# Layer 0's modulation in four blocks, and layer 1's linear-attention query for a window of 133 tokens

**Profile.** How to read it: one execution, slowest core, us unless ns; L and a number is a source line. 1 busy time by engine, 2 the same in 40 slices (tenths; PEclk the granted TensorE clock), 3 DMA queues, 4 the chain that set the end, 5 groups by cost and what they waited for, 6 DMA issues and landing times.

```text
span 820.7 us, 13457 instructions; the slowest of 8 cores (814.3 to 820.7 us)
## 1 busy us (share of the span) xinstructions
PE 763.9 (93%) x5567; PEld 623.8 (76%) x5567; DVE 381.9 (47%) x710; ACT 278.7 (34%) x493; POOL 149.8 (18%) x80
## 2 busy tenths in 40 slices
PE   2799999999999999999999989999999999999765
PEld 2466677777788877877779679999999997766543
DVE  2365672567776575877338954000013352333201
ACT  4143443458778238363424541000101211021001
POOL 2122144226551472224400000000000000000000
PEclk9899999999999999999999999999999999999998
DMA  8978731262410265111609999999984999999994
GB/s 232 318 228 250 230 97 41 69 184 86 142 69 36 103 199 211 52 52 53 230 1 286 339 346 325 322 307 344 299 291 155 310 341 336 340 322 340 337 341 169
DMA packets 35432, 179.17 MB, mean 218 GB/s; under 512 B 4998, under 2 KB 6156, under 8 KB 18732
## 3 DMA queue, kind: packets, MB, share of 16 engines
q1 hardware_dynamic: 31692, 165.70, 61.1%
q10 hardware_dynamic: 3680, 12.62, 5.1%
HBM read 178.04 MB, written 0.26 MB: 217 GB/s over the span
## 4 chain that ended last, share of the span: by engine, by line
PE 69%; DMA 14%; DVE 6%; SPq 4%; ACT 3%; issue 2%; POOL 1%; ACTq 0%; DVEq 0%; POOLq 0%
PE ps L1633 15%; PE ps L2203 8%; PE ps L1722 5%; PE ps L1724 5%; PE ps L2138 5%; PE ps L1723 5%; DMA ring<-ffn_in_stream 4%; DMA ring<-ffn_out_stream 4%; SPq L738 4%; PE ps L1474 3%; PE ps L1475 3%; PE ps L1476 3%; DMA gate_w<-w_ada 3%; DMA ada_w<-w_ada 2%; DMA raw_both<-layer_stream 2%
## 5 line engine op out<-in xcount | busy, mean ns | idle before, releaser
L1633 PE MATMUL ps<-hw,ring 128*128 128x130 f32 x1152 | 130.9, 275 | 0.2 <-DVE hw L2760 0.2
L1633 PEld LDWEIGHTS ps<-hw,ring 128*128 128x128 f32 x1152 | 130.0, 190 | 1.2 <-ACT rn L1336 0.8
L899 POOL TENSOR_TENSOR wl_both<-raw_both,wh_both 128x1024 fp32r<-128x1024 f32 x31 | 76.7, 2490 | 127.6 <-ACT wh_both L1128 70.8
L1722 PE MATMUL ps<-wh_both,xh 128*128 128x512 f32 x192 | 78.4, 408 | 1.3 <-ACT u_in L1109 0.7
L2203 PE MATMUL ps<-ring,h_own 128*64 128x256 f32 x608 | 72.4, 380 | 6.5 <-DMA ring<-ffn_in_stream 6.5
L1724 PE MATMUL ps<-wl_both,xh 128*128 128x512 f32 x192 | 75.1, 391 | 0.0
L1723 PE MATMUL ps<-wh_both,xl 128*128 128x512 f32 x192 | 74.9, 390 | 0.0
L877 POOL TENSOR_TENSOR wl_both<-raw_both,wh_both 128x1024 fp32r<-128x1024 f32 x20 | 49.7, 2510 | 110.1 <-ACT wh_both L959 106.0
L2203 PEld LDWEIGHTS ps<-ring,h_own 128*64 128x64 f32 x608 | 41.9, 137 | 22.8 <-DVE turned L2830 5.2
L1474 PE MATMUL ps<-xh,wh_both 128*128 128x512 f32 x128 | 52.8, 412 | 1.2 <-ACT q L1109 0.6
L2561 DVE SCALAR_TENSOR_TENSOR conv<-u_in,conv_w,conv 128x512 f32<-128x512 f32 x48 | 52.3, 1090 | 1.7
(11 more groups left out here) (378 smaller groups left out, 1299.8 us busy)
## 6 DMA issues: line engine op xcount, KB each, us to landing
ring<-ffn_in_stream SPq DMA_DIRECT2D x44, 1024.0 KB, 28.8
ring<-own_stream SPq DMA_DIRECT2D x28, 1024.0 KB, 12.9
raw_both<-layer_stream SPq DMA_DIRECT2D x26, 1024.0 KB, 9.1
ring<-mixer_stream SPq DMA_DIRECT2D x12, 1024.0 KB, 7.9
ring<-layer_stream SPq DMA_DIRECT2D x10, 1024.0 KB, 16.5
ring<-ffn_out_stream SPq DMA_DIRECT2D x10, 1024.0 KB, 32.6
ada_w<-w_ada SPq DMA_DIRECT2D x16, 512.0 KB, 16.1
ada_late<-w_ada ACTq DMA_DIRECT2D x16, 512.0 KB, 9.1
```

Source lines behind the costliest of these rows:

```text
L899: last = nc.gpsimd.tensor_tensor(wl_both[:, :, cols], raw_both[:, :, cols], wh_both[:, :, cols].bitcast(F32), ALU.subtract)
L1633: last = nc.tensor.matmul(ps[:, bank + t, 0:width], wt[:, at_:at_ + P], src(k), start=(k == 0), stop=(k == KT - 1))
L1722: nc.tensor.matmul(dst, xh[:, k, cols], wh_both[:, :, w], start=(k == 0), stop=False)
```

**Timings so far.**

| what | value |
|---|---|
| median of 3 runs | 819.65 us (818.43 to 826.55) |
| the profiled execution's own time | 822.43 us |
| its span, slowest core (5) | 820.7 us (cores: 814.3 to 820.7) |
| TensorE matmul busy | 763.9 us (93%) |
| VectorE, ScalarE, GpSimd busy | 381.9, 278.7, 149.8 us |
| chain that ended last | PE 69%, DMA 14%, DVE 6%, SP queue 4%, ACT 3% |
| HBM read | 178.04 MB |

**Reference program.**

```python
c_act = jax.nn.silu(c)
for l in range(DEPTH):                       # 2 layers
    mod = c_act @ w_ada[l] + b_ada[l]
    shift, scale, gate = jnp.split(mod, 3, axis=-1)
    h = rms_norm(x, norm_g[l]) * (1.0 + scale[:, None]) + shift[:, None]
    proj = h @ w_in[l]
    gq, gk, gv, glr, gz, dq, dk, dv, dz = split_columns(proj)   # gq: 256 columns
    gqkv = jax.nn.silu(causal_depthwise_conv(concatenate([gq, gk, gv]), conv_w[l]))  # 4 taps
    gq, gk, gv = jnp.split(gqkv, ...)
    o_gla = gla_branch(gq, gk, gv, glr, gz, ...)      # states over chunks of 64 tokens, read by gq
    o_diff = diff_branch(dq, dk, dv, dz, ...)
    x = x + gate[:, None] * (concatenate([o_gla, o_diff]) @ w_out[l])
# then: x + 0.5*swiglu, + hybrid mixer (a 3-tap convolution over tokens), + 0.5*swiglu, rms_norm
```

**Patch.** Layer 0: `ada_w` comes in four blocks of 256 columns of shift and of scale (`AW`); unit 1's weights are loaded behind the first block, and the rank weights ahead of all. With each block TensorE runs two feature steps of units 0 and 1 (four accumulators) and of the rank products. The stages that stood by index beside units 0 and 1 stand later in the list. Layer 1: the query unit leaves the list of units (`SKIPPED` is a place in the parity of the two buffers that nothing fills); its weights are the first load of the ring, issued between the loads of unit pairs, as are the next two ring loads. The window is picked with three more tokens before it (`WQ` = 133), normalized earlier, and the query is made from it by `feature_pair`, a convolution of 130 outputs and a silu; the picks of `gq` are gone.

```diff
+SKIPPED = L_UNITS + L_CONV - 1
+BACK = CONV_K - 1
+WQ = W + BACK
-L1_RAW = (tuple(range(L_CONV, L_CONV + L_Q)) + tuple(range(L_CONV + L_Q + L_K + L_V, L_CONV + L_Q + L_K + L_V + L_Z))
+L1_RAW = ((0,) + tuple(range(L_CONV, L_CONV + L_Q)) + tuple(range(L_CONV + L_Q + L_K + L_V, L_CONV + L_Q + L_K + L_V + L_Z))
...
 # layer_order
-    put(1, "gate_rows")
-    put(3, "lr")
-    put(3, "gate_turn")
+    put(7, "lr")
-    put(6, "gate")
-    put(7, "gate_ln")
-    put(11, "decay")
-    put(13, "decay_turn")
+    put(8, "gate")
+    put(9, "gate_ln")
+    put(12, "decay")
+    put(14, "decay_turn")
     for m in range(KT):
-        put(2 * m + 2, "conv", m)
+        put(max(2 * m + 2, 7), "conv", m)
...
-            if n == 4 + piece * 8 // 5:
+            if n == 8 + piece * 8 // 5:
                 order.append(("ada", piece))
...
 # second_order
-    parts = [("part", stage, j, p) for stage, n in (("conv", L_CONV), ("k", L_K), ("v", L_V))
-    after = {1: ["gate_rows"], 3: ["lr", "gate_turn"], 6: ["gate"], 7: ["gate_ln"], 5: ["window_x"],
-             10: ["window_norm"], 11: ["decay"], 13: ["decay_turn"], 26: ["k_norm"]}
+    parts = [("part", stage, j, p) for stage, n in (("conv", L_CONV - 1), ("k", L_K), ("v", L_V))
+    after = {1: ["gate_rows", "window_x"], 3: ["lr", "gate_turn"], 6: ["gate"], 7: ["gate_ln"],
+             8: ["window_norm"], 11: ["decay"], 13: ["decay_turn"], 22: ["k_norm"]}
-    for m in range(KT):
-        put(2 * m + 2, "conv", m)
+    for m in range(2, KT):
+        put(2 * m - 2, "conv", m)
+    put(12, "gq")
+    put(15, "gq_act")
...
 # SyncE
-            for b in range(2):
-                for j in range(TB):
+            sp.dma_start(wr_raw[:], ins["w_lr"]).then_inc(rank_in, 16)
+            for b in range(TB):
+                for half, ks in enumerate(K_HALVES):
                     for a in range(2):
-                        sp.dma_start(ada_w[b][:, 2 * j:2 * j + 2, a],
-                                     ins["w_ada"][0, 2 * j:2 * j + 2, :, a * D + b * S:a * D + b * S + S]
+                        sp.dma_start(ada_w[b][:, ks, a],
+                                     ins["w_ada"][0, ks, :, a * D + b * AW:a * D + b * AW + AW]
...
-            sp.dma_start(raw[1], ins["layer0_stream"][1]).then_inc(raw_landed[1], 16)
+                if b == 0:
+                    sp.dma_start(raw[1], ins["layer0_stream"][1]).then_inc(raw_landed[1], 16)
...
+                            if n == 1 and chunk + 2 * i == SKIPPED - 1:
+                                ring_load(0)
+                            elif n == 1 and chunk + 2 * i == SKIPPED + 1:
+                                ring_load(1)
+                                ring_load(2)
...
 # TensorE, layer 0's start
-                    ada_tile(0, 0)
-                    norm_spread(0)
-                    for j in range(1, TB):
-                        ada_tile(0, j)
-                    constant_products(3)
-                    ada_turn(0)
-                    constant_products(2)
-                    ada_tile(1, 0)
-                    constant_products(2)
-                    claim(0, unit0, 0)
-                    chunk_ready(0, unit0, 0)
-                    first_steps(*first, range(0, 1))
-                    ada_tile(1, 1)
-                    first_steps(*first, range(1, 3))
-                    ada_tile(1, 2)
-                    ada_tile(1, 3)
-                    first_steps(*first, range(3, 4), (0,))
-                    ada_turn(1)
-                    first_steps(*first, range(3, 4), (1,))
-                    constant_products(4)
-                    first_steps(*first, range(4, KT))
+                    norm_spread(0)
+                    constant_products(12, 0)
+                    for j in range(TB):
+                        ada_tile(0, j)
+                        constant_products(2, 0)
+                    ada_turn(0)
+                    constant_products(6, 0)
+                    for u in range(FIRST_UNITS):
+                        claim(0, unit0, u)
+                    chunk_ready(0, unit0, 0)
+                    for b in range(TB):
+                        ks = range(2 * b, 2 * b + 2)
+                        last_block = b == TB - 1
+                        for tiles in ((0,), (1,)) if last_block else ((0, 1),):
+                            first_steps(*first, ks, tiles)
+                        if b == 0:
+                            pe.wait_ge(lr_w, 1)
+                            rank_steps(0, ks)
+                            half_ready(0, unit0 + 1, 0, 0)
+                        first_steps(*first, ks, (0,), 1)
+                        if b == 0:
+                            half_ready(0, unit0 + 1, 0, 1)
+                        if not last_block:
+                            for j in range(TB):
+                                ada_tile(b + 1, j)
+                        first_steps(*first, ks[:1], (1,), 1)
+                        if not last_block:
+                            ada_turn(b + 1)
+                        first_steps(*first, ks[1:], (1,), 1)
+                        if b:
+                            rank_steps(0, ks)
...
+                    elif stage == "gq":
+                        feature_pair((whole_back, whole_back), lambda k: (w_h, k + 1))
...
 # VectorE
-                        select(xw[:], [(b, x_pad[:, :, b * P:b * P + W]) for b in range(TB)])
+                        select(xw, [(b, x_pad[:, :, b * P:b * P + W]) for b in range(TB)])
+                        select(xq[:, :, 0:BACK], [(b, x_pad[:, :, b * P - BACK:b * P]) for b in range(1, TB)])
...
+                    elif stage == "gq_act":
+                        dve.wait_ge(*pair_read(PAIR["gq"]))
+                        before_ = u_q[:, :, 0:BACK + 1]
+                        link(nc.vector.tensor_scalar(before_, before_, edge[:, 0:1], None, ALU.mult))
+                        for m in range(2):
+                            link(nc.vector.tensor_scalar(qg[:, m], u_q[:, m, 0:W], conv_w[:, 1, m, 0:1], None, ALU.mult))
+                        for j in range(1, CONV_K):
+                            for m in range(2):
+                                link(nc.vector.scalar_tensor_tensor(
+                                    out=qg[:, m], in0=u_q[:, m, j:j + W], scalar=conv_w[:, 1, m, j:j + 1],
+                                    in1=qg[:, m], op0=ALU.mult, op1=ALU.add))
+                        dve.sem_inc(picked, 1)
...
-            gq = conv[:, 0:2]
-            select(qg[:, :, 1:P + 1], [(b, gq[:, :, b * P:b * P + P]) for b in range(TB)])
-            select(qg[:, :, 0:1], [(b, gq[:, :, b * P - 1:b * P]) for b in range(1, TB)])
-            select(qg[:, :, W - 1:W], [(b, gq[:, :, b * P + P:b * P + P + 1]) for b in range(TB - 1)])
```

**After the run.** Change in run time: +1.6%.

| | before | after |
|---|---|---|
| time, median | 826.54 us of 5 runs (818.43 to 859.74) | 836.64 us of 5 runs (834.08 to 909.04) |
| after over before | | 1.0156 [1.01, 1.0213] |
| the profiled execution | 822.43 us, span 820.7 us | 836.64 us, span 834.9 us |

Run again beside the kernel before on another chip, the changed kernel took 839.88 us against 819.48, a ratio of 1.0235 [1.0216, 1.0254]. It is slower; the forecast was 805. The ratios leave the most disturbed runs out, so they aren't the quotients of the medians.

The account below looks back on a forecast made before the run. TensorE was taken to bound the kernel at both places, except at the very start, bound by the modulation weights. Gains of 8 + 9 = 17 us, less 2 for new waits, gave 805 us, range 796 to 816.

Parts of the forecast that it names:

- layer 0's start: Start of layer 0: blocks of two features let units 0, 1 and rank products run while weights land; gain 8 us.
- layer 1's query: Layer 1: the query unit's 48 products, 10.9 us, become 16 window products, 1.8 us; 9 us of TensorE gained.
- new waits: Whole kernel: 2 us taken off the 17 us gain for waits that the change adds.
- case for a slower kernel: Last block delayed to about 60 us, TensorE waiting 20 us in layer 1: about 830 us; chance of slower 0.05.
- The landing: Layer 0's start: the last modulation weights land at about 51 us, 47.4 before; unit 2 follows at about 61.5.
- the 8 us that the forecast gave a block: Layer 0's start: 28 products of 0.23 us, 16 short ones and a turn, against about 7 us for its 2 MB.
- counted no gain there: Layer 1: the window's norm, waiting for squares on ScalarE, now stands nearer the gate's chain; no gain counted.

**Why the prediction was wrong.**

The forecast was 805 us: 8 us from layer 0's start, 9 us from layer 1's query, 2 us back for new waits. The kernel took 836.64 us (ratio 1.0156 [1.01, 1.0213]), and 839.88 us (1.0235 [1.0216, 1.0254]) when it was run again on a second chip. Two things together made that: a pair of cores lost part of TensorE's clock, for which the forecast had no step, and on the other cores the gains that it added up didn't come. The forecast's case for a slower kernel, about 830 us, is near the measured time by chance: its last block did start at about 60 us, but for TensorE's own work and not for late weights, TensorE's wait in layer 1 was 4.2 to 5.8 us and not 20, and what set the time was the clock.

**The main cause of the slower time is the clock of a pair of cores.** In all 12 runs of the changed kernel at least two cores had a lowered mean clock (below 0.96, the others above 0.975) and ended last. In the two profiled ones a pair stood for about 150 us at a granted clock of 0.81; in the first of them core 6 ended at 834.9 us with a mean clock of 0.955, and the six cores with 0.986 or more at 812.5 to 818.9. From 100 to 180 us that core ran 366 matrix instructions, and one with the full clock 451. The kernel before shows the same fall, but in 8 of the 24 timed runs beside these kernels. In the first five runs of the kernel before, three of which took 826.5 us or more, the cores aren't on record. What brings it out is open. It isn't the denser start of layer 0 alone: with only layer 1's part of the change in the kernel it came in 8 of 10 runs, and in the profiled one of these at about 365 us. It isn't one place either: in one profile of the changed kernel it began at 40 us, in another at 366 us, and with the convolutions of layer 0 and the window's norm of layer 1 moved later it began at 330 and at 480 us. With those moved and the filler products taken out it came in 3 of 6 runs. That resumed work after an idle TensorE sets it off would fit the profile in which it follows TensorE's wait for the window's norm by some 10 us, but another core of that execution had the same wait and kept its clock, so this isn't shown.

**On cores that kept their clock the change gave next to nothing**: a median of 815.3 us beside 815.0 before on the second chip, and 816.8 in the first runs, where the one execution of the kernel before with its cores on record has 818.0. The 17 us went as follows.

- *Layer 0's start, 8 us forecast: the step that failed.* The forecast let the unit behind units 0 and 1 (unit 2) follow the last landing of modulation weights by 4 us and one block of products, at 61.5 us. The landing was forecast well: 51 us, where the last load was issued at 38.4 us and loads took 12 us at the median. But TensorE was not waiting for it. From the first feature step, at 34.4 us on core 0, to unit 2 at 71.3 it has 36.9 us of work in four blocks, 2.5 us of three short waits included, and none of these is for the modulation's weights. Even four blocks of the 8 us that the forecast gave a block would have ended at 66. A block takes 8.95 us: 28 products in 7.0 us, where 28 times 0.23 us had been counted, and the 16 short products (32 records) and the turn in 2.0. Before, five of the eight groups of modulation products ran ahead of the first step, between TensorE's waits for the weights; after, three of the four blocks' groups, 5.6 us, run behind it. What the blocks could take out was those waits, 5.3 to 8.5 us on the eight cores, less what their own order adds, and the forecast priced the gain by the landing instead. Unit 2 began at a median of 70.1 us in the second profile, for 69.4 before without the late tiles and gate products that the change puts behind it.
- *The filler, not in the forecast.* The change has 26 constant products ahead of the first step, which the diff shows, and they stand on TensorE's path. Without them the first step starts 4 us earlier and the cores that keep their clock end 3.5 to 5.0 us earlier (811.8 us for 815.3 and 816.8).
- *Order on VectorE in layer 0, against 2 us forecast for all new waits.* Convolutions moved to place 7 stand ahead of the gate's step on VectorE. On core 1 ScalarE waits 12.5 us for that step, the copy of a unit's result stands behind it in ScalarE's order, and TensorE waits 2.9 us for the accumulators and then runs at 0.57 of the clock for 4 us (87.5 to 91.5 us; 1.00 over 80 to 84). VectorE's convolution and its gate step on that core after:

```profile
79.22 2.33 DVE L2643 SCALAR_TENSOR_TENSOR conv<-u_in,conv_w,conv 128x512 f32<-128x512 f32 x3
81.46 1.22 DVE L2652 TENSOR_SCALAR log_a<-ps 128x1024 f32<-128x1024 f32 x1
```

then ScalarE:

```profile
82.71 1.03 ACT L1257 ACTIVATE k_sq<-ps 128x1024 f32<-128x1024 f32 x1 [12.48 <-DVE log_a L2652]
...
87.15 0.58 ACT L1146 ACTIVATE u_in<-ps 128x512 f32<-128x512 f32 x1
```

then TensorE, whose products are 0.43 us apart after the wait and 0.23 ahead of it:

```profile
87.78 0.55 PE L1522 MATMUL ps<-xh,wh_both 128*128 128x512 f32 x1 [2.94 <-ACT u_in L1146]
88.14 0.63 PE L1523 MATMUL ps<-xl,wh_both 128*128 128x512 f32 x1
88.56 0.63 PE L1524 MATMUL ps<-xh,wl_both 128*128 128x512 f32 x1
```

  In all, layer 0 ended about 3 us later than before (last step of layer 1's first unit, median 330.2 us for 327.0 before, in the profile of the second run), where 8 us earlier was forecast. The wait isn't won back by moving the convolutions behind the gate's step: with that done TensorE waited 3.2 us for split weights at 105 to 111 us, behind a ScalarE that waited 8.5 to 10.2 us for VectorE's next small step, and layer 0 ended no earlier.
- *Layer 1's query, 9 us forecast: the mechanism was right, but two terms were mis-sized.* The window query's 16 products were priced at 1.8 us, at 10.74/96 = 0.11 us each. The 96 are records, two for each unsplit product, so a product costs twice that: the query's 32 records took 3.65 us, which leaves 7.3 of the 9 us. The second term is the new wait. From the end of layer 1's first unit to the last product of the key and value units TensorE needs 96.1 to 97.7 us for 98.7 to 100.4: 2 to 3 us gained. The forecast saw that the window's norm moved next to the gate's chain on ScalarE, and counted no gain there; it should have counted a loss. TensorE's wait for the squares grew from 1.8 us to between 4.2 and 5.8, the norm's products behind it took 3.5 to 3.9 us instead of 2.1 to 3.3, and on core 0 the granted clock over 345 to 365 us fell from 1.00 to 0.83. With the norm moved behind the chain (and the filler out) the same stretch took 89.8 to 92.7 us, about 8 us less than before.

With the filler out, the convolutions behind the gate's step and the window's norm behind the gate's chain, the cores that keep their clock end at 805.6 us, 9.4 us ahead of the kernel before, nearly all of it from layer 1. Unit 2 then starts at a median of 65.8 us, 3.6 ahead of the 69.4, but layer 0 ends only 0.7 us earlier than before. So most of layer 1's term was there to be had, the start's was less than half there and was lost again in layer 0's waits, and the change as it stood had 2 to 3 us of the first and none of the second.

**What to carry to other kernels.**

Work that is let start earlier gains at most the wait that it fills, here 5.3 to 8.5 us: add up TensorE's own work from the new start to the end of the stage before taking the last landing as the bound, and count filler as work. Before dividing a busy time by a count, check in the kernel how many records a product has. Moving a stage in the list of an in-order engine moves all that stands behind it; follow what the engine does just ahead of the moved stage, price a wait of TensorE with the slower products behind it as well as its length, and look whether the wait is gone or has only moved. On eight cores look at the list of spans and clocks before anything else, and compare cores that keep their clock, for a lowered pair can hide a gain: with filler and waits out the median time was 818.98 us for 819.48 before, while the cores that kept their clock were 9.4 us ahead.

**What the runs showed of the hardware.**

TensorE's granted clock has, beside its two levels, a steady stretch at 0.81 of the full clock, which in these profiles took about 150 us; cores with a mean clock near 0.955 ended 16 to 20 us after those that kept theirs, by the medians of each kernel. It came on pairs of cores (0 and 1, 2 and 3, 4 and 5, 6 and 7), on several pairs or on all eight, beginning at places from 40 to 480 us, and it ended while TensorE stayed as busy as before: core 6 of the changed kernel was busy for 79.83 of 80 us at 0.80 and for 59.93 of the 60 us from 190 us on, at 0.97.

The Trainium skill, "TensorE: Matmul & The Clock Gate", section "Seeing it yourself", tells of a peak-current limiter that takes a whole die to 13/16 of the clock once a third core of it runs dense matmuls, and holds it there while the load lasts. The level agrees with the 0.81 of these rows. The scope and the holding mostly don't: here it was mostly two of a die's four cores with the other two at 1.00 under the same work, and it was given back after about 150 us while TensorE stayed busy, so for these kernels the measurement decides. One run does look like the section: in a run of the kernel before, the four cores of one die had mean clocks of 0.814 to 0.816 over the whole of it and ended at 912.9 to 916.2 us.

Over 20 to 40 us the DMA engines of core 5 moved 299 GB/s after the change, when the modulation's rows were half as long and a unit's weights were loaded among them, and 317 before. What of the difference is the row length isn't separated.
